# The attention output of each 512 queries transposed by a DMA instead of TensorE

## The edit

The steps `yfox` and the TensorE form of `ytr` are gone. `ytr` is now a step of the SyncE queue: it waits for the division and issues one DMA transpose from the `tmp` tile straight to the feature-major tile. What waited for `yfox`, or for `ytr` to free `tmp4` or `tmp5`, waits for a DMA semaphore, one for each of the two tiles. `ytr` no longer takes a bank of the `qk` ring.

```diff
-                late = [[("ytr", k), ("yfox", k)]]
+                late = [[("ytr", k)]]
...
-        elif kind == "ytr":
-            take(step, "bank", next_of("S", (0, 1, 2)), ("yfox", k))
...
+    for kind, k in steps:
+        if kind == "ytr":
+            s = place[("orec", k)] - 4
+            ytr_count[s] += 16
+            ytr_value[k] = (s, ytr_count[s])
...
+        def turned(k):
+            s, value = ytr_value[k]
+            return s_ytr[s], value
...                                                     # SyncE
+                elif kind == "ytr":
+                    b, h, qb = k
+                    e.wait_ge(*at("onorm", k + (1,)))
+                    if h == 0 and b:
+                        for s in range(4):
+                            e.wait_ge(s_y[s], ost_value[(b - 1, s)])
+                    s, value = ytr_value[k]
+                    nc.sync.dma_start_transpose(out=yfox_tile(h)[:, tcols(qb)].rearrange("p (a b) -> p a b", a=4),
+                                                in_=yq_tile(k)[0]).then_inc(s_ytr[s], 16)
...                                                     # TensorE
-                                e.wait_ge(*at("yfox", (b, 7, T)))
+                                e.wait_ge(*turned((b, 7, T)))
...
-                elif kind == "ytr":
-                    yq, _ = yq_tile(k)
-                    e.wait_ge(*at("onorm", k + (1,)))
-                    for q in range(4):
-                        m = nc.tensor.transpose(out=bank[place[step]].bitcast(BF16)[:, q * 128:(q + 1) * 128],
-                                                in_=yq[:, q * 128:(q + 1) * 128], identity=ident_bf[:])
-                    m.then_inc(sem["ytr"], 1)
...                                                     # ScalarE gsig, VectorE lfadd and orec
-                        e.wait_ge(*at(*free))
+                        e.wait_ge(*(turned(free[1]) if free[0] == "ytr" else at(*free)))
...                                                     # VectorE
-                elif kind == "yfox":
-                    b, h, qb = k
-                    e.wait_ge(*at("ytr", k))
-                    if h == 0 and b:
-                        for s in range(4):
-                            e.wait_ge(s_y[s], ost_value[(b - 1, s)])
-                    nc.vector.tensor_copy(out=yfox_tile(h)[:, tcols(qb)],
-                                          in_=bank[place[("ytr", k)]].bitcast(BF16)[:, 0:512]).then_inc(sem["yfox"], 1)
```

More of the change, by code:

```diff
@@ L579, in build_program @@
             dtr_value[k] = (s, dtr_count[s])
+    ytr_value = {}
+    ytr_count = [0] * 2
+    for kind, k in steps:
[3 more added lines that the diff above has]
+            ytr_value[k] = (s, ytr_count[s])
     xt_value, yt_value = {}, {}
@@ L608, in semaphore @@
             return es.enter_context(nc.semaphore(name))
-        sem = {kind: semaphore("s_" + kind) for kind in per_kind if kind not in ("part", "xload", "yload", "x1st", "ost", "dtr")}
+        sem = {kind: semaphore("s_" + kind) for kind in per_kind if kind not in ("part", "xload", "yload", "x1st", "ost", "dtr", "ytr")}
         s_dtr = [semaphore(f"dtr{i}") for i in range(2)]
+        s_ytr = [semaphore(f"dyt{i}") for i in range(2)]
         s_w = {p: semaphore(f"dw{p[0]}{p[1]}") for ps_ in W_PLACES for p in ps_}
@@ L825, in sync_program @@
                 e.wait_ge(s_dtr[s], dtr_count[s])
+                e.wait_ge(s_ytr[s], ytr_count[s])
         def pool_program(e):
@@ L922, in tensor_program @@
                 free = before.get(step)
-                if kind in ("ss", "tr", "wf", "dz", "dc", "de", "cols", "qk", "xqk", "xpv", "xl", "pv", "ytr") and free:
+                if kind in ("ss", "tr", "wf", "dz", "dc", "de", "cols", "qk", "xqk", "xpv", "xl", "pv") and free:
                     e.wait_ge(*at(*free))
```

## The computation

```python
def block(args):                       # decay attention, 8 heads of width 128
    qb, cb, i = args
    logits = einsum('bhqd,bhkd->bhqk', qb, kh) * scale
    logits = logits + cb[..., None] - c[:, :, None, :]
    logits = jnp.where(q_pos[:, None] >= k_pos[None, :], logits, -jnp.inf)
    p = jax.nn.softmax(logits, axis=-1)
    return einsum('bhqk,bhkd->bhqd', p, vh)
...
merged = (sigmoid(ga) * (y_conv @ w_br_conv[l])
          + sigmoid(gb) * (y_fox @ w_br_fox[l])
          + sigmoid(gc) * (y_xa @ w_br_xa[l]))
```

## Where the time went without the edit

| | before |
|---|---|
| median of 2 timed runs | 3010.55 us (3010.1 to 3011.01) |
| the profiled execution | 3005.28 us |
| its span (slowest core, core 0) | 3003.7 us |
| spans of the other cores | 2994.6 to 3002.2 us |
| TensorE busy | 2898.5 us (96%) |
| ScalarE busy | 1284.7 us (43%) |
| VectorE busy | 1022.0 us (34%) |
| chain that ended last, TensorE's share | 89% |

### Profiler output for the unedited kernel

How to read it: one execution, slowest core, us unless ns; L and a number is a source line. 1 busy time by engine, 2 the same in 40 slices (tenths; PEclk the granted TensorE clock), 3 DMA queues, 4 the chain that set the end, 5 groups by cost and what they waited for, 6 DMA issues and landing times.

```text
span 3003.7 us, 46107 instructions; the slowest of 8 cores (2994.6 to 3003.7 us)
## 1 busy us (share of the span) xinstructions
PE 2898.5 (96%) x15877; PEld 1420.6 (47%) x16194; DVE 1022.0 (34%) x1722; ACT 1284.7 (43%) x2194; POOL 210.4 (7%) x303
## 2 busy tenths in 40 slices
PE   6999999999999999999999999999999999999999
PEld 3555555445444444444445555554444444444444
DVE  3344444323344422122213443442333434221111
ACT  4577776324471432134116677761326514310110
POOL 1211000001000000000000000000010000000000
PEclk9999999999999999999999999999999999999999
DMA  8799301337323545575571211013462216444323
GB/s 173 99 113 115 48 1 22 36 46 109 36 36 39 186 124 133 158 185 142 133 129 16 36 16 22 9 15 50 67 82 29 50 29 217 120 127 151 108 81 102
DMA packets 238287, 254.50 MB, mean 85 GB/s; under 512 B 43594, under 2 KB 191216, under 8 KB 238064
## 3 DMA queue, kind: packets, MB, share of 16 engines
q0 software_dynamic: 169648, 153.65, 32.1%
q1 hardware_dynamic: 67488, 97.54, 11.4%
q10 hardware_dynamic: 928, 0.35, 0.1%
HBM read 293.99 MB, written 50.86 MB: 115 GB/s over the span
## 4 chain that ended last, share of the span: by engine, by line
PE 89%; issue 3%; DMA 3%; ACT 2%; DVE 2%; SPq 0%; DVEq 0%; ACTq 0%; POOL 0%; another core or an unknown queue 0%; POOLq 0%
PE bank L961 71%; PE bank_tr L961 5%; PE bank L1038 4%; PE bank L1021 3%; PE bank L874 3%; DMA out<-Q 1%; DMA W<-w_in 1%; PE bank_tr L874 1%; ACT pb L1174 1%; PE bank_tr L988 0%; ACT tmp L1164 0%; PE bank L1025 0%; PE bank L1046 0%; DVE tmp L1339 0%; DVE R L1324 0%
## 5 line engine op out<-in xcount | busy, mean ns | idle before, releaser
L961 PE MATMUL bank<-R,W 128*128 128x512 bf16 x4320 | 1031.7, 380 | 16.8 <-ACT tmp L1214 4.5
L961 PEld LDWEIGHTS bank<-R,W 128*128 128x128 bf16 x4416 | 424.9, 98 | 498.3 <-issue 22.3
L1174 ACT ACTIVATE pb<-bank,bias_all,key_scale 128x512 bf16<-128x512 f32 (+3 forms) x640 | 445.2, 712 | 216.2 <-PE bank L1021 121.3
L961 PE MATMUL bank<-VYC,W 128*128 128x512 bf16 (+1 forms) x1564 | 359.5, 370 | 1.7
L961 PE MATMUL bank<-R,VYC 128*128 128x512 bf16 x1446 | 328.4, 380 | 1.5
L1214 ACT ACTIVATE tmp<-bank 128x512 f32<-128x512 f32 x176 | 104.9, 597 | 474.3 <-PE bank L961 466.8
L1180 ACT ACTIVATE tmp<-bank 128x512 f32<-128x512 f32 x192 | 114.6, 597 | 437.0 <-PE bank L961 419.6
L1437 DVE TENSOR_TENSOR VYC<-bank,tmp 128x512 bf16<-128x512 f32 x176 | 121.8, 692 | 477.8 <-PE bank L961 389.0
L1038 PE MATMUL bank<-VYC,pb 128*128 128x129 bf16 x2176 | 227.7, 220 | 25.8 <-DVE tmp L1339 19.2
L1038 PEld LDWEIGHTS bank<-VYC,pb 128*128 128x128 bf16 x2176 | 168.9, 98 | 161.2 <-issue 57.5
L961 PEld LDWEIGHTS bank<-VYC,W 128*128 128x128 bf16 x1600 | 156.4, 98 | 176.8 <-issue 1.9
(11 more groups left out here) (141 smaller groups left out, 2477.0 us busy)
## 6 DMA issues: line engine op xcount, KB each, us to landing
W<-w_in POOLq DMA_DIRECT2D x62, 512.0 KB, 8.5
xt<-x SPq DMA_DIRECT2D x52, 512.0 KB, 6.0
Q<-out SPq DMA_DIRECT2D x64, 256.0 KB, 3.3
out<-Q SPq DMA_DIRECT2D x64, 256.0 KB, 2.8
VYC<-w_fg POOLq DMA_DIRECT2D x24, 512.0 KB, 7.5
W<-w_fu POOLq DMA_DIRECT2D x22, 512.0 KB, 5.9
VYC<-w_fu POOLq DMA_DIRECT2D x22, 512.0 KB, 4.4
W<-w_fo POOLq DMA_DIRECT2D x22, 512.0 KB, 4.7
```

Of the source, the lines that this page charges most:

```text
L961: m = nc.tensor.matmul(out, lhsT=l, rhs=r, start=(i == 0), stop=(i == len(pairs) - 1))
L1174: act(out=pbs[place[step]][:, c0:512], in_=bank[place[("qk", k)]][:, c0:512], func=AF.Exp, scale=key_scales(h, j // 4)[:, j % 4:j % 4 + 1] ...
```

## Expected

The prediction took TensorE to bound the kernel where the change acts. From 3010.6 us it took off 14 us for transposes and added 1 us for stalls, giving about 2998 us, with a range from 2989 to 3016 us.

## Timing with the edit

Change in run time: -0.66%.

The changed kernel took 2987.56 us in the median of 11 executions, and the kernel before 3006.53 us in the median of 10, of which the two of the first table (3010.55 us) are the first; so the ten came out 4 us below those two. The medians of the others are 2987.2 and 3005.8 us, 18.7 us apart. The ratio is 0.9934, with a 95% interval from 0.9922 to 0.9945. That is 16.5 to 23.5 us less, 19.8 us at the middle: faster, and by less than 2%.

A forecast was written before the change was run, and what follows sets the result against it.

The forecast's parts named there:

- TensorE bounds attention, and four transposes take 0.22 us of it, 14 us for 64 blocks.: Attention: TensorE is busy 422.8 of 445 and 396.8 of 415 us, so removing four transposes per block saves 14 us.
- The freed bank and the VectorE copy give little, as neither limits.: Attention: the freed bank of the ring and the removed VectorE copy were said to give little; no size was given.
- The DMA transposes are off the path.: Attention: added transfers stay off the path if quick enough; a transfer of twice this size landed in 3.1 to 18.0 us.
- the 1.5 us of the prediction: Time to issue a transfer of twice this size, on a queue said to be otherwise idle: 1.5 us.
- The tile was estimated to be written again 16 us later: Attention: the transfer's tile is written again two blocks later, at the shortest about 16 us, for blocks of 4 and 8 steps.
- Stalls of 1 us in the likeliest case, 5 us at most.: Waits for DMA transposes: rare, together 0 to 5 us, likelier in the first sequence; the sum adds 1 us.
- The sum starts from 3010.6 us.: Whole kernel: 3010.6 us before the change, less 14 us, plus 1 us, gives about 2998 us.
- The strongest way to a slower time in the prediction: First sequence: transposes behind weight casts land after 20 us or more, delaying divisions and TensorE; about 3061 us, chance 0.05.

## Looking back

### Why the prediction was wrong

The change made the kernel faster by 0.66% (19.8 us), where 13 us were forecast. The main cause is that TensorE, which bounds attention, no longer does four transposes for each of 64 blocks: with them alone put back the stages of attention and merge grew by 13.6 us, of the 18.9 us that lie between the two kernels there, and the whole kernel by 14.5 us. The other 5 us are products that no longer wait for a PSUM bank that a VectorE copy has yet to free: with the bank and the copy alone put back the stages grew by 8.6 us and the whole kernel by 5.4 us. With both back the stages grew by 20.2 us.

- *TensorE bounds attention, and four transposes take 0.22 us of it, 14 us for 64 blocks.* Right: with the transposes alone put back, the stages grew by 13.6 us, 0.21 us a block.
- *The freed bank and the VectorE copy give little, as neither limits.* This is the step that failed. The sum had nothing for it. Each alone does give nothing: with a skipped turn in the ring put back the stages grew by 0.3 us, with a copy that holds no bank by 0.9 us, both within the scatter. Together, as a bank that waits for its copy, they gave 5 us beside the transposes (18.9 - 13.6). The bank was given back only by the copy, and the copy stood in VectorE's queue behind convolution taps and casts: at one place it started 1.17 us after the transposes had ended, and the next key product that was given the bank stood idle. At the start of the first merge one product waited 1.69 us for the bank of a copy whose data it doesn't need; that wait went, and the first merge stage lost 3.0 us (2.2 us of them came back with bank and copy), while the second, where the bank falls to a later product, lost none. VectorE's share of busy time, 44% in attention, told nothing about this.
- *The DMA transposes are off the path.* Right, with little to spare. On the profiled core they landed after 2.4 to 13.9 us, 3.1 us in the median, and the waits list no engine that waited for one. Their issue took 1.2 us in the median; the 1.5 us of the prediction was the median of the existing transposes, whose rows don't show that the queue was idle. The tile was estimated to be written again 16 us later; for the transpose issued at 174.16 us the division that does it starts at 190.27 us, 16.1 us later. While the weight casts ran, 14 transposes took 10.1 to 13.9 us (up to 14.2 us on other cores). With all the removed work put back beside them, the stages were those of the kernel before within 1 us.
- *Stalls of 1 us in the likeliest case, 5 us at most.* No wait for a transpose is listed. With all the removed work put back beside the DMA transposes the stages stood 1.3 us above the kernel before, so a cost of 1 us is neither shown nor excluded.
- *The sum starts from 3010.6 us.* That was the median of two executions; ten, with these two among them, gave 3006.5 us. So 4 of the 10.4 us by which the forecast missed are the level of the kernel before, and 6.4 us are the change. Applied to 3010.6 us, the measured ratio gives 2990.7 us, inside the range, and the same sum from 3006.5 us gives about 2994 us with a range that starts at 2985 us, below the measured time. So the range missed by both together.

Some of this could have been read from the kernel before. Its waits list key products that wait for the copy, 1.1 us in the first attention stage and 0.5 us in the second, and its timeline has the 1.69 us at the merge. The rows add up to 3.3 us where the experiments gave 5 us; where the rest comes from isn't shown.

The Trainium skill, "VectorE: DVE Perf Modes", section "Rules for kernel authors", advises TensorE for a 128x128 transpose where a PSUM destination will do, and the DMA otherwise. In this kernel the measurement decides the other way: the DMA route takes 2.4 us or more to land against 0.39 us for four transposes on TensorE and 0.42 us for the copy, and the kernel is 0.66% faster with it, because here TensorE is the engine that is full and nobody waits for the result.

### What to carry to other kernels

Where TensorE is busy all the time, count a PSUM bank's hold as well as its instructions: from the product that takes it to the end of the copy that frees it, in the copying engine's own order of work. A lightly loaded engine can still free a bank late, so look in the waits and the timeline for products that wait for a copy whose data they don't read. A transpose whose result is wanted much later than the slowest landing can go to the DMA, if its source tile isn't written again sooner than that.

### What the runs showed of the hardware

A DMA transpose of 128x512 bf16 within SBUF landed after 2.4 us in the second sequence (median), where the share of DMA was 0.25 in the stretch around it. In the first it landed after 11.7 us (median of 14) until 300 us, where weight casts run and the DMA engines moved 119 GB/s, and after 2.4 us (median of 17) from there on, at 33 GB/s. Its issue took 1.2 us of the SyncE queue in the median, and 1.4 us or more beside the casts. Each added 544 packets (102304 - 67488, over 64). The casts of that time take 50 us and more to land. These are medians over the whole first stretch, so the 27 transposes are of both kinds:

```profile
w_fo<-w_ffn_out POOLq DMA_DIRECT2D x10, 512.0 KB, 63.8
...
w_fg<-w_ffn_in POOLq DMA_DIRECT2D x5, 512.0 KB, 51.3
...
VYC<-tmp SPq DMA_TRANSPOSE x27, 3.8
Q<-tmp SPq DMA_TRANSPOSE x4, 11.7
```

Transposes on another queue, issued while those were under way, took longer than later ones but weren't held to that time: 14 of them landed in 10.1 to 13.9 us. The strongest way to a slower time in the prediction, landings of 20 us and more behind the casts, didn't occur.
